# First attention: where a step's value products and the turned reciprocals stand in TensorE's order

## The edit

TensorE's loop only. In step g, V(g - 1) moves from the end of the step to right behind S(g + 2), ahead of E(g,0) (in steps s = 0 it stood there before). R stands at the end of its own step g, behind E(g,1), where it stood in the middle of step g + 1, behind E(g + 1,0). No instruction is added or taken away, on any engine, and the other engines' lists stay as they are.

```diff
                     if g + 2 < DCT * NS:
                         scores(g + 2)
+                    if g:
+                        values(g - 1)
                     if s == 0 and g:
-                        values(g - 1)
                         turn_values(pp)
                     turn_probs(g, 0)
-                    if g and chunks[(g - 1) % NS][1] == 0:
-                        turn_recips(g - 1)
                     if woven and late:
                         unit(*woven, 0)
                     if woven:
                         unit(*woven, 1)
                     turn_probs(g, 1)
-                    if s:
-                        values(g - 1)
+                    if chunks[s][1] == 0:
+                        turn_recips(g)
```

## What the kernel has to compute

```
q = rms_norm(q.reshape(B, S, N_HEADS, HEAD_DIM), g_q[l]) * (HEAD_DIM ** -0.5)
k = rms_norm(k.reshape(B, S, N_HEADS, HEAD_DIM), g_k[l])
v = v.reshape(B, S, N_HEADS, HEAD_DIM)
y_attn = dilated_mixture(q, k, v).reshape(B, S, D_ATTN)
...
s = jnp.einsum("bnqhd,bnkhd->bnhqk", qb, kw, preferred_element_type=jnp.float32)
e = jnp.exp(s - m)
den = jnp.sum(e, axis=-1, keepdims=True)
p = e / den
o = jnp.einsum("bnhqk,bnkhd->bnqhd", p.astype(vw.dtype), vw)
```

## The kernel as it stood

| | |
|---|---|
| device time, median of 3 runs | 3313.92 us (3311.24 to 3316.96) |
| profiled execution, first to last instruction | 3315.1 us, the only time that is given of it |
| TensorE busy | 3218.8 us, 97% |
| VectorE, ScalarE, GpSimd busy | 1648.7, 1122.1 and 994.1 us |
| mean granted TensorE clock | 0.986 of full speed |

### Profiler output for the unedited kernel

How to read it: one execution, slowest core, us unless ns; L and a number is a source line. 1 busy time by engine, 2 the same in 40 slices (tenths; PEclk the granted TensorE clock), 3 DMA queues, 4 the chain that set the end, 5 groups by cost and what they waited for, 6 DMA issues and landing times.

```text
span 3315.1 us, 52199 instructions
## 1 busy us (share of the span) xinstructions
PE 3218.8 (97%) x20554; PEld 2851.7 (86%) x20554; DVE 1648.7 (50%) x2786; ACT 1122.1 (34%) x2097; POOL 994.1 (30%) x688
## 2 busy tenths in 40 slices
PE   8999999999999999999999999999999999799997
PEld 6677768788888888899899899999999999799997
DVE  5554556755554545666666623255555043522223
ACT  3433333333322214555555531155455110300002
POOL 3112224787772323222222142200100222122221
PEclk9999999999999999999999999999999999899998
DMA  4011112122234112000000012100000221478888
GB/s 158 26 32 33 33 64 102 64 77 77 77 103 190 45 44 97 20 24 23 20 20 20 14 46 84 67 25 28 24 22 20 90 85 56 179 248 310 312 310 293
DMA packets 80581, 294.97 MB, mean 89 GB/s; under 512 B 11298, under 2 KB 16226, under 8 KB 77200
## 3 DMA queue, kind: packets, MB, share of 16 engines
q1 hardware_dynamic: 67296, 243.92, 20.8%
q0 software_dynamic: 6160, 18.63, 2.3%
q10 hardware_dynamic: 6944, 29.90, 2.3%
HBM read 239.39 MB, written 47.70 MB: 87 GB/s over the span
## 4 chain that ended last, share of the span: by engine, by line
PE 56%; DVE 2%; ACT 1%; issue 1%; DMA 0%; POOL 0%; SPq 0%; POOLq 0%; ACTq 0%; DVEq 0%
PE PS L658 14%; PE PS L3104 7%; PE PS L3566 7%; PE PS L646 6%; PE PS L3168 4%; PE PS L3596 4%; PE PS L3320 4%; PE PS L3135 3%; PE PS L3397 3%; PE PS L3362 3%; PE PS L3169 0%; PE PS L3117 0%; PE PS L3333 0%; PE PS L3398 0%; DVE affT L2957 0%
## 5 line engine op out<-in xcount | busy, mean ns | idle before, releaser
L680 POOL CAST w_hi<-ring 128x1024 fp32r<-128x1024 f32 x130 | 135.8, 1044 | 1572.9 <-PE PS L658 407.2
L682 POOL TENSOR_TENSOR w_lo<-ring,w_hi 128x1024 fp32r<-128x1024 f32 x130 | 332.4, 2557 | 10.5
L2215 ACT ACTIVATE EA<-EA,small_sb 128x1040 f32<-128x1040 f32 x144 | 166.6, 1157 | 186.1 <-DVE small_sb L2634 186.0
L2634 DVE CUSTOM_DVE_ANT_0 EA<-PS,biasH,low_a 128x1024 f32<-128x1024 f32 x128 | 163.7, 1279 | 57.8 <-PE PS L3135 57.7
L3104 PE MATMUL PS<-u_hi,w_hi 128*128 128x348 f32 x504 | 173.5, 344 | 0.0
L3104 PE MATMUL PS<-u_lo,w_hi 128*128 128x348 f32 x504 | 162.1, 322 | 0.0
L3104 PE MATMUL PS<-u_hi,w_lo 128*128 128x348 f32 x504 | 161.9, 321 | 0.0
L1611 DVE TENSOR_TENSOR hid_lo<-hid,hid_hi 128x1024 fp32r<-128x1024 f32 x44 | 92.1, 2133 | 118.5 <-ACT hid_hi L1253 118.5
L1703 PE MATMUL PS<-u_hi,w_hi 128*128 128x512 f32 x352 | 147.0, 418 | 3.0 <-POOL w_lo L682 2.3
L1900 PE MATMUL PS<-t_hi,slot_hi 128*128 128x512 f32 x352 | 138.8, 394 | 5.6 <-DVE t_lo L1512 3.9
L3168 PE MATMUL PS<-Va,PTa 128*128 128x128 f32 (+1 forms) x1152 | 139.9, 275 | 0.0
(11 more groups left out here) (496 smaller groups left out, 8314.6 us busy)
## 6 DMA issues: line engine op xcount, KB each, us to landing
ring<-in_stream SPq DMA_DIRECT2D x130, 512.0 KB, 3.7
w_gate_sb<-in_w_gate SPq DMA_DIRECT2D x64, 512.0 KB, 7.1
w_up_sb<-in_w_up SPq DMA_DIRECT2D x64, 512.0 KB, 8.1
w_down_sb<-in_w_down SPq DMA_DIRECT2D x64, 512.0 KB
gu_raw<-in_gate_up SPq DMA_DIRECT2D x22, 1024.0 KB, 5.7
hid_keep<-hid_out SPq DMA_DIRECT2D x17, 512.0 KB, 2.9
hid<-hid_keep ACTq DMA_DIRECT2D x15, 512.0 KB, 16.6
x_keep<-xT ACTq DMA_DIRECT2D x1, 4176.0 KB, 14.6
```

The source lines that it names most:

```text
L680: pool.tensor_copy(w_hi[j][:, :, :], w_raw[j][:, :, :]).then_inc(S["w_rounded"], 1)
L682: pool.tensor_tensor(w_lo[j][:, :, :], w_raw[j][:, :, :], w_hi[j][:, :, :], ALU.subtract).then_inc(S["w_split"], 1)
L2215: act.activation(e[0:m, :], e[0:m, :], ACT.Exp, scale=-1.0, bias=small[0:m, 8 + 2 * par + k:9 + 2 * par + k], accum_out=small[0:m, 12 + 2 ...
L2634: dve.tensor_tensor_reduce(e[0:m, 0:T1], wide(2 * k, T1, m), bias, -1.0, low_a[0:m, t, k:k + 1], ALU.add, ALU.min, low).then_inc(S["aa_max ...
```

## On the chip

Change in run time: +1.1%.

The changed kernel takes 3353.45 us (median of 4 runs, 3351.77 to 3354.28), the kernel before in the same session 3312.58 us: a ratio of 1.0114, 95% interval 1.0102 to 1.0127, slower. The profiled execution's span grew from 3315.1 to 3350.0 us; that is 34.9 us where the medians differ by 40.9, as the profiled execution is the longest of the four of the kernel before and the shortest of the four of the changed one. The first attention, from its first scores (line 1740) to the sums over `attn_acc` (line 550), grew from 394.42 to 432.54 us: +38.1 us. It started 3.3 us earlier, which is outside the change, and what follows it did not change.

The account below looks back on a forecast made before the run. TensorE, busy for 3218.8 of 3315.1 us, was taken as the bound, so order matters only through gaps, spacing and clock. Terms of 18.3 + 9.1 + 3.8 + 0.6 - 4.6 + 3.4 = +30.6 us gave 3345 us, range 3327 to 3358.

Parts of the forecast that it names:

- term 1: Steps 0, 1 and 2 of each pair: R stalls for VectorE's result, 1.45 to 1.6 us each, +18.3 us.
- term 2: Step 4, pairs 1 to 3: V(3) waits for ScalarE's r_cols, 3.04 us three times, +9.1 us.
- term 3: Last pair: V stalls 1.5 us in step 2 and 2.3 in step 4, +3.8 us; zero from step 6 on.
- term 4: Step 7 of the first pair: R(6) waits for the result and delays S(9), +0.6 us.
- term 5: Closer spacing of TensorE's instructions, 0.12 us in each of 38 steps with or next to a unit, -4.6 us.
- term 6: TensorE's granted clock falls behind two of four long stalls, 1.7 us each, +3.4 us.
- Rival A: V(3) in step 4 is not late, as ScalarE's square roots come forward: +14.3 us, 3328 us; chance 0.09.
- Rival B: The clock falls at every stall, 16 x 1.7 us: +54.4 us, 3368 us; chance 0.08.
- the signs that the prediction itself named: Wrong if V(3) has no gap, stalls stand in unforecast steps, or the stage grows under 20 or over 45 us.
- Rival C: Early values free VectorE, ending its 42.2 us of waits and the scores' 7.3 us: faster, 3302 us; chance 0.02.
- Rival D: Nothing measurable, as the order is not what decides; chance 0.01.

Follow-up runs that it names:

- act_copy_first: Changed kernel with ScalarE's square roots for the keys and their table load behind the copy r_cols of step 4, pairs 1 to 3: 3341.75 us, ratio 1.0082.
- best_pe: Changed kernel with R after next step's first unit part, V(3) between unit parts, V(10) ending step 11, last pair's old order from step 6: 3317.80 us.
- best_pe_v37: `best_pe` with V(37) of the last pair also moved to the end of step 2: 3312.56 us, ratio 0.9993 to the kernel before.
- best_queues: Changed kernel; VectorE's reciprocals and result before scores reading, ScalarE's key roots behind r_cols, V(10) ending step 11, last pair's old order from step 6: 3321.86 us.
- r_alone: Kernel before with only R moved to the end of its own step, V left at the step's end: 3339.99 us, ratio 1.0072.

## Looking back

### Why the prediction was right, and where it was not

The direction and the range held: 3353 us in 3327 to 3358, and the forecast of 3345 was 8 us short (as a difference of medians, 30.6 us were forecast and 40.9 measured). The errors did not cancel: three of them, of 2.0, 2.2 and 2.7 us, lie on the same side and make up nearly all that is missing in the stage. By its own steps, in us of the profiled stage:

| step | predicted | measured |
|---|---|---|
| term 1, R in steps 0 to 2 | +18.3 | +19.2 (12 waits, 18.0 listed and 0.1 each) |
| term 2, V(3), pairs 1 to 3 | +9.1 | +8.8 |
| term 3, V(37) and V(39) | +3.8 | +3.3 |
| term 3, tail from step 6 | 0 | +2.7 |
| term 4, step 7 of the first pair | +0.6 | +0.9 |
| term 5, spacing | -4.6 | -4.4 |
| term 6, clock | +3.4 | +5.4 |
| scores in step 0, pairs 2 to 4 | none | +2.2 |
| sum | +30.6 | +38.1 |

The measured value of term 5 is what is left of the 38.1 us when all others are taken off. The tail's 2.7 us are on like content: the table of the experiments has 38.13 and 39.76 us for it, but V(40), 1.0 us long, stood in it before and stands in pair 4 now.

- **Term 1** was right in mechanism, and two experiments from two queues show it. Its size was low by 0.07 us for each R: TensorE started 0.15 us after VectorE's end, not the 0.06 us of the one row that I took the earlier trace rows.
- **Term 2** was right in mechanism and within 0.2 us a wait in size; ScalarE's queue is shown as the cause by `act_copy_first`. Rival A (V(3) is not late) fell.
- **Term 3** went wrong where it said that V "falls into gaps" from step 6 on. R(42), R(44) and V(46) wait there for what stands behind other work in VectorE's and ScalarE's queues, and the old order gives 1.9 us back. The other 0.8 us of the 2.7 was not told apart. V(37) was 1.1, not 1.5 us; but the row hid more than it showed, as the wait of 3.05 us in `best_pe` says.
- **Term 5** came out at its size, 1.44 us for each middle pair, though only as a remainder. That this gain is real and small is also what `best_pe_v37` shows, with its middle pairs 1.36 us below before.
- **Term 6** was too low. I took two falls, and three came at V(3), which cost 3 x 1.7 us; the other 0.3 us is the fall behind the longest gap, which lasted twice as long as before while TensorE stood still for 2.7 us of it. (The clock column has 6.8 us more, 11.9 against 5.1, since it counts that time too.) The fourth long gap, 2.11 us in the last pair, had none. The trace of the kernel before had a nearer pair of waits than the two that I weighed, 4.81 us with a fall and 1.59 us without one: 2.01 and 0.48 us with four transposes between them, and a fall behind them (rows below this list). By these, stalls of 2.3 to 3.0 us were nearer to a fall than to none. The advice of the Trainium skill that the prediction cites ("TensorE: Matmul & The Clock Gate", section "Why this matters for your kernels") is for gaps longer than 2.1 us; here the clock fell behind some gaps of 2.0 to 2.1 us and not behind others, and the measurement decides. The two executions of the changed kernel have 11.9 and 15.3 us in the clock column with the same waits. The Trainium skill ("TensorE: Matmul & The Clock Gate", section "What's actually happening") states, of the matmuls at a kernel's start, that the number at the slow clock differs from run to run of one kernel; these two executions show the like in the middle of one. Rival B (a fall at every stall) fell: there was none behind the 1.44 and 1.57 us waits.
- **What I missed** is the wait of the scores in step 0. I had asked of each moved instruction what it waits for, and of each queue behind it too; I had not asked what the moved V(10) had covered for its neighbour in its old place. By the signs that the prediction itself named, this counts against it: stalls stood in steps where it had none, these three and those of the tail (1.79, 2.19 and 2.29 us).
- **Rival C** (VectorE freed) fell: 39 of VectorE's 42 us of waits for value products did go, and the stage got longer. The scores' waits went from 7.3 to 3.4 us, but the 4.81 us of the earlier trace rows only changed their name, to R(6)'s 4.99. Rival D (nothing measurable) fell with the ratio of 1.0114.

The rows for term 6, from the kernel before: TensorE in the last pair, and the granted clock (third number from the end) behind it:

```profile
460.36 0.66 PE L646 MATMUL PS<-eye_sb,E 128*128 128x128 f32 x4 [2.01 <-ACT E L1058]
461.49 0.76 PE L646 MATMUL PS<-eye_sb,E 128*128 128x128 f32 x4 [0.48 <-ACT E L1058]
```

```profile
462.00:465.00 3.00, 3.00 (x21) 2.49 (x20) 1.23 (x3) 2.69 (x4) 1.09 (x1) 0.50 0.00 0
```

### What to carry to other kernels

An instruction moved forward brings its own wait forward with it; read the other engine's queue backwards from the releaser (a reading of scores, a table load and two square roots here) and the wait can be forecast, here to 0.2 us for R and V(3) and to 0.4 us for V(37). Then ask the second question: what did it cover where it stood, and whose wait, listed small today, is only small because another wait stands ahead of it. Waits of the same kernel add until one covers another, so take them away in pairs before pricing the last.

### What the runs showed of the hardware

- The granted clock is not a function of the program alone. Behind the same wait of 2.86 us it fell once, twice or not at all; a fall costs some 1.7 us, and two executions of one kernel differed by 3.4 us in the stage with the same waits. Behind 2.11 us it fell in `act_copy_first` and not in the changed kernel; in 24 waits of 1.15 to 1.57 us ahead of R (two executions) it never did. In the tail, where TensorE has small products only, it also fell behind 2.01 us (the kernel before) and 1.82 us (`best_pe`).
- Filling a gap of 2.9 us with matmuls of no use made the work behind it faster by 1.6 us a pair.
- In the tail of `best_queues` TensorE was busy for 13.28 of 14 us, and the granted clock was 0.51. What keeps it down there was not tried.
- From a value product to VectorE's result and back to a transpose cost TensorE 0.56 us in `r_alone`, the same to 0.01 us in all five later tiles of the second pair.
